# First stage of a two-block transformer kernel: where x is loaded, squared, summed and copied by token

### What is the reference?

```python
mod   = silu(c) @ w_mod + b_mod            # 1024 -> 6144; the first 2048 are needed first
sh1, sc1, ... = split(mod, 6)
mod_c = silu(c_ctx) @ w_mod + b_mod
hc = modulate(ctx, g_mix, csh1, csc1)      # modulate = rmsnorm(a, g) * (1 + scale) + shift
hx = modulate(x,   g_mix, sh1,  sc1)
...
q, k, v, it, lf, o = mlstm_inputs(hx, w_in, b_gate)     # queries first
...
x = x + ga1 * y                            # x itself is needed again, by token
```

### What was edited?

- SP: the constants are loaded behind chunk 3, and XF behind chunk 6, between it and the two halves of chunk 7.
- ACT: the squares of x stand between the two halves of chunk 7. The `mrow` copies come before the first half of chunk 8, and Ln and Exp behind it. Two groups of x (0 and 1) are copied by token behind chunk 10, ahead of the squares of ctx.
- DVE: no pairs of squares of x, and no copy of x among the modulation chunks. Groups 2 and 3 of x are copied by token behind the rests of chunk 9, ahead of the coefficients of ctx.
- PE: the statistic of x is summed over all eight tiles of squares, behind all eight modulation chunks and ahead of the transposes of `mrow`. All four groups of x are transposed behind those, into banks 0, 1, 2 and 6. The four filling products go away. The wait for the x copies moves ahead of the keys.

```diff
-        def dve_first_pairs(dve):
...
         def pe_first_stat(pe):
-            pe.wait_ge(s_pair, 1)
-            for j in range(2):
+            for j in range(DT):
+                if j % 4 == 0:
+                    pe.wait_ge(s_sq, j + 4)
                 ins = mm(bank[7][:, 0:SEQ], ones, SQF[:, j], j == 0)
             ins.then_inc(s_stat, 1)
...
-        X_BANKS = (4, 5, 6, 0)
+        X_BANKS = (0, 1, 2, 6)
...
             for k in range(DT):
-                if k == 4:
-                    pe.wait_ge(s_in[6], 16)
-                    pe.wait_ge(s_in[3], 16)
-                    for n in range(3):
-                        turn_x(n)
-                    pe_first_stat(pe)
...
-            pe.wait_ge(s_ln, 1)
+            pe.wait_ge(s_in[6], 16)
+            pe_first_stat(pe)
             for g in range(4):
                 pe.wait_ge((s_mrow, s_mrow2)[g // 2], g % 2 + 1)
...
-            turn_x(3)
-            pe.wait_ge(s_xc, 3)
-            pe_fill(pe, 3, ident, XF[:, 0], 4)
+            pe.wait_ge(s_in[3], 16)
+            for n in range(4):
+                if n == 3:
+                    pe.wait_ge(s_mm0, 1)
+                turn_x(n)
             pe_first_chunks(pe, U["x1"], c)
...
             pe.wait_ge(s_lo, c + 3)
-            pe.wait_ge(s_mm0, 1)
             gates(1, hhi, hlo)
+            pe.wait_ge(s_xc, 4)
             keys(0, 0)
...
-            for j in range(4):
+            for j in range(DT - 1):
                 halves_of(j)
+            act_first_half(act, DT - 1)
             act_first_squares(act)
-            x_tokens(0)
-            halves_of(4)
-            x_tokens(1)
-            for j in range(5, 8):
-                halves_of(j)
-            act_rstd(act, N_X1, D)
-            act_first_half(act, c)
+            act_second_half(act, DT - 1)
             for g in (2, 3):
...
+            act_first_half(act, c)
+            act_rstd(act, N_X1, D)
             act_second_half(act, c)
             act_first_half(act, c + 1)
...
             act_split(act, c + 2)
+            x_tokens(0)
+            x_tokens(1)
             act_squares(act, N_CTX, lambda j: XC[:, j], lambda j: (s_in[2], 16), False)
...
-            x_tokens(3)
...
-                if j == 3:
-                    dve_first_pairs(dve)
-                    dve.wait_ge(s_xt, 3)
-                    nc.vector.tensor_copy(xrow(1, 0), bank[X_BANKS[2]][:]).then_inc(s_xc, 1)
...
             dve_halves(dve, c + 1)
+            for n in range(2, 4):
+                dve.wait_ge(s_xt, n + 1)
+                nc.vector.tensor_copy(xrow(*GROUPS[n]), bank[X_BANKS[n]][:]).then_inc(s_xc, 1)
             link(dve, nc.vector.tensor_tensor(modc[:], pm[:, 1], cols[:, 0:FIRST_MODS], ALU.add))
...
             chunks(0, 4)
+            sp.dma_start(con[:, 0:2 * P], const_d[:, 0:2 * P]).then_inc(s_in[6], 16)
+            chunks(4, 7)
             sp.dma_start(XF[:], xT).then_inc(s_in[3], 16)
-            sp.dma_start(con[:, 0:2 * P], const_d[:, 0:2 * P]).then_inc(s_in[6], 16)
-            chunks(4, 8)
+            chunks(7, 8)
```

More of the change, by code:

```diff
@@ L545, in pe_ctx_stat @@
         def pe_ctx_stat(pe):
-            pe.wait_ge(s_pair, 2)
+            pe.wait_ge(s_pair, 1)
             for j in range(2):
@@ L1412, in pe_lstm @@
                 for m in range(4 * g, 4 * g + 4):
-                    ins = nc.tensor.transpose(bank[7][:, SEQ + 4 * m:SEQ + 4 * m + 4], mrow[:, m * P:(m + 1) * P],
+                    ins = nc.tensor.transpose(bank[6][:, 4 * m:4 * m + 4], mrow[:, m * P:(m + 1) * P],
                                               ident[0:4, 0:4])
             ins.then_inc(s_mT, 1)
-            turn_x(3)
-            pe.wait_ge(s_xc, 3)
-            pe_fill(pe, 3, ident, XF[:, 0], 4)
+            pe.wait_ge(s_in[3], 16)
[3 more added lines that the diff above has]
+                turn_x(n)
             pe_first_chunks(pe, U["x1"], c)
@@ L1449, in values @@
                 pe_wide(pe, c + 5 + j, 4 * (j % 2), [bank[b + 4 * (j // 2)][:] for b in range(4)], his, los)
-            pe.wait_ge(s_xc, 4)
             values(0)
@@ L1716, in dve_lstm @@
             nc.vector.tensor_reduce(CG[:, 0:2 * FIRST_MODS],
-                                    bank[7][:, SEQ:SEQ + 4 * FIRST_MODS].rearrange("p (m t) -> p m t", t=2), AX.X, ALU.add)\
+                                    bank[6][:, 0:4 * FIRST_MODS].rearrange("p (m t) -> p m t", t=2), AX.X, ALU.add)\
                 .then_inc(s_mm0, 1)
```

### What does the profiler show before the change?

One profiled execution on the slowest core, in us unless ns is written; L12 is line 12 of the kernel. 1 busy time (PEld: TensorE's weight loads), 2 busy tenths in 40 slices (PEclk: granted clock), 3 DMA queues, 4 the chain that ended last, 5 costly groups with the idle time before them and its releaser, 6 DMA issues.

```text
span 1358.8 us, 18999 instructions
## 1 busy us (share of the span) xinstructions
PE 1338.1 (98%) x7406; PEld 1155.9 (85%) x7406; DVE 1122.8 (83%) x1659; ACT 779.3 (57%) x1145; POOL 12.9 (1%) x28
## 2 busy tenths in 40 slices
PE   8999999999999999999999999999999999999998
PEld 5988978888878888889878888888888897888886
DVE  7978787998989988879789888889887798796652
ACT  7722857676376555474475555476553757755542
POOL 0000000000000000000000000000000000000000
PEclk9999999999999999999999999999999999999999
DMA  9778445865949878777449879768889652575561
GB/s 377 285 241 302 152 157 188 297 245 199 381 185 325 298 285 330 299 259 272 165 182 329 291 287 335 292 244 319 296 283 386 218 202 93 220 264 190 192 217 33
DMA packets 64936, 343.57 MB, mean 253 GB/s; under 512 B 7408, under 2 KB 9920, under 8 KB 36688
## 3 DMA queue, kind: packets, MB, share of 16 engines
q1 hardware_dynamic: 62448, 335.35, 67.7%
q0 software_dynamic: 2224, 6.86, 1.5%
q10 hardware_dynamic: 176, 0.16, 0.0%
HBM read 341.25 MB, written 1.09 MB: 252 GB/s over the span
## 4 chain that ended last, share of the span: by engine, by line
PE 89%; DVE 4%; ACT 3%; DMA 2%; issue 1%; SPq 0%; ACTq 0%; DVEq 0%
PE bank L336 88%; DMA raw<-w_stream 2%; ACT T L836 1%; ACT rstd L738 1%; PE bank L693 1%; DVE wlo L332 1%; DVE X L930 0%; ACT whi L301 0%; PE bank L1136 0%; DVE SGC L911 0%; DVE wlo L287 0%; ACT whi L275 0%; DVE XN L871 0%; PE bank L2495 0%; DVE QR L2338 0%
## 5 line engine op out<-in xcount | busy, mean ns | idle before, releaser
L336 PE MATMUL bank<-hh,whi 128*128 128x512 f32 (+1 forms) x2160 | 484.6, 364 | 1.2 <-ACT SGC L1209 0.5
L332 DVE TENSOR_TENSOR wlo<-raw,whi 128x2048 fp32r<-128x2048 f32 x197 | 450.1, 2287 | 35.3 <-ACT whi L301 35.2
L301 ACT ACTIVATE whi<-raw 128x2048 fp32r<-128x2048 f32 x197 | 376.8, 1915 | 128.7 <-DMA raw<-w_stream 79.7
L336 PEld LDWEIGHTS bank<-hh,whi 128*128 128x128 f32 x2160 | 380.4, 189 | 60.9 <-issue 1.8
L336 PE MATMUL bank<-hh,wlo 128*128 128x256 f32 x1896 | 289.4, 283 | 0.0
L336 PEld LDWEIGHTS bank<-hh,wlo 128*128 128x128 f32 x1896 | 261.4, 191 | 8.2
L336 PE MATMUL bank<-whi,hid_hi 128*128 128x512 f32 x440 | 172.0, 391 | 0.0
L336 PE MATMUL bank<-wlo,hid_hi 128*128 128x512 f32 x440 | 171.3, 389 | 0.0
L336 PE MATMUL bank<-whi,hid_lo 128*128 128x512 f32 x440 | 171.3, 389 | 0.0
L1026 DVE SCALAR_TENSOR_TENSOR mring<-mring,con 128x1024 f32<-128x1024 f32 x107 | 130.2, 1220 | 15.7 <-DMA mring<-m_stream 15.7
L1223 ACT ACTIVATE GU<-bank 128x512 f32<-128x512 f32 x100 | 59.1, 591 | 104.8 <-PE bank L336 104.8
(11 more groups left out here) (344 smaller groups left out, 1418.6 us busy)
## 6 DMA issues: line engine op xcount, KB each, us to landing
raw<-w_stream SPq DMA_DIRECT2D x217, 1024.0 KB, 5.5
mring<-m_stream SPq DMA_DIRECT2D x139, 512.0 KB, 5.0
cb<-m_stream SPq DMA_DIRECT2D x53, 512.0 KB, 5.6
con<-gate_rows POOLq DMA_DIRECT2D x8, 512.0 KB, 7.1
raw<-w_stream SPq DMA_DIRECT2D x4, 512.0 KB, 7.4
con<-const_d SPq DMA_DIRECT2D x1, 1472.0 KB, 14.9
XF<-xT SPq DMA_DIRECT2D x1, 1024.0 KB, 13.3
XC<-ctxT SPq DMA_DIRECT2D x1, 1024.0 KB, 10.1
```

What stands on the lines that cost most here:

```text
L301: nc.scalar.activation(w_hi(c, 0, CW), raw[:, c % RAW_SLOTS], ACT.Copy).then_inc(s_hi, 1)
L332: nc.vector.tensor_tensor(w_lo(c, 0, CW), raw[:, c % RAW_SLOTS], w_hi(c, 0, CW).bitcast(f32), ALU.subtract).then_inc(s_lo, 1)
L336: return nc.tensor.matmul(out, lhsT, rhs, start=start, stop=True, skip_group_check=True)
```

### How long did it take before?

| what | value |
|---|---|
| time, median of 3 runs | 1362.35 us (1361.59 to 1362.79) |
| the profiled execution, its own time | 1360.7 us |
| its span, first to last instruction | 1358.8 us |
| PE busy in the span | 1338.1 us (98%) |
| DVE busy | 1122.8 us (83%) |
| ACT busy | 779.3 us (57%) |

### Faster or slower?

New time over old: 1.0046, so close to no change.

| kernel | median | executions | against before |
|---|---|---|---|
| before | 1362.09 us | 1360.0 to 1363.48 (6) | |
| changed | 1368.78 us | 1366.34 to 1370.1 (6) | 1.0046, 95% interval [1.0035, 1.0057] |

The change costs 6.7 us, where 5.75 was forecast (1368.78 us against 1368.1). The profiled execution of the changed kernel took 1368.04 us, with a span of 1366.1 (before 1358.8).

What follows compares the result with a forecast made beforehand. TensorE bounds the kernel, running without a gap from 43.43 us, so delays ahead pass to the end. First hhi +4.5 and gates +1.25 sum to 5.75 us, on 1362.35 giving 1368.1 us; range 1365.6 to 1371.9.

Steps and rivals of the forecast that it cites:

- both terms: First hhi 4.5 us later through statistic and ScalarE's order; gates 1.25 us later through VectorE's copies of x.
- Loads: Chunks 4 to 6 land about 2.5 us sooner, chunk 7 and all behind as before; nothing gained at modulation's end.
- Last half of chunk 7: ScalarE's order replaces VectorE's backlog as what decides; TensorE starts this half at 31.4 instead of 30.74, +0.65 us.
- The statistic: Sixteen TensorE instructions ahead of the mrow transposes take 3.45 us, ending at 36.1; all on the path, Ln waits.
- free statistic: Statistic costs nothing, ScalarE's order alone remains: first hhi +2.4 us; as a rival 1366.0 us, chance 0.08.
- ScalarE behind the statistic: Ln, Exp and two halves queue behind the sum; first hhi at 38.9 instead of 34.42, +4.5 us; VectorE's way 38.3.
- Work that costs nothing: Sixteen x transposes (1.9 us) fit TensorE's 2.9 us wait for the first hlo; removed filling products and pairs gain nothing.
- Copies: Two VectorE copies of x (1.28 us) delay chunk 10's rest, so TensorE waits +1.25 us at gates; bounds 0 to 2.4.
- The clock: Rival: clock falls at pauses ahead of the statistic, instructions 0.44 apart, 3.6 us more, 1371.7 us; chance 0.15.
- a sign of being wrong: In the changed profile, the statistic's instructions on TensorE coming 0.44 us apart would show the prediction wrong.
- The other place: Clock may fall in TensorE's queries behind the transposes; half of their 7.85 us at the lower level costs 3.9 us.
- Not slower: Rival: later stages (100 to 1359 us) take the delay back as TensorE's waits shrink; 1364 us, chance 0.10.

Runs made afterwards that it cites:

- second profile: The changed kernel run once more, unaltered, against the changed kernel: median 1370.69 us, 1.0061 against before.
- load order alone: Changed kernel keeping its load order and x transposes, no filling products; squares, pairs, statistic and ScalarE's order put back, copies on ScalarE behind chunk 11: 1362.14 us, 1.0001.
- moving the halves: Changed kernel with ScalarE's second half of chunk 8 and first half of chunk 9 ahead of Ln and Exp: 1368.42 us.
- pairs experiment: Changed kernel with the pair additions of the squares back on VectorE, TensorE summing two tiles instead of eight: 1365.46 us, ratio 1.0025.
- three parts undone: Changed kernel with filling products on TensorE, pair additions back on VectorE, and x copies on ScalarE behind chunk 11: 1365.93 us.
- copies: Changed kernel with all four x copies by token on ScalarE behind the rounding of chunk 11, none on VectorE: 1369.18 us.
- pure delay: Kernel before with twelve filling products (24 instructions) added on TensorE ahead of the gates: 1366.7 us, 1.0036.
- kept warm: Changed kernel with seven filling products on TensorE ahead of chunk 7's halves (3 and 4): 1368.30 us, ratio 1.0043.

### Why was the prediction right, point by point?

The direction was right, and so was the mechanism of both terms; at the upper clock level, at which the forecast was made, both came out a little smaller than forecast (4.15 for 4.5, 1.09 for 1.25). The second profile agrees step by step:

| step | forecast | measured (second profile) |
|---|---|---|
| PE at the last half of chunk 7 | 31.4 | 31.16 |
| statistic, from and length | 32.5, 3.6 | 32.19, 3.62 |
| Ln | 36.1 | 35.85 |
| first hhi | 38.9 (+4.5) | 38.57 (+4.2) |
| wait at the gates | +1.25 | +1.1 |
| gates | +5.75 | +5.24 |

- *Loads*: right. Chunk 7's first half was rounded at 26.00 (26.2 forecast), and the load order alone measured 1.0001.
- *Last half of chunk 7*: right. The squares between its halves stand at 26.97 and the second half at 28.86, and TensorE begins 0.4 to 0.5 us later than before at either clock level.
- *The statistic*: the row of the filling product gave its price at the upper clock to 0.02 us: 0.216 us between instructions of this float32 type. What it adds is less than its length, since ScalarE still has the `mrow` copies and a half of chunk 8 to do beside it: Ln waits 1.91 us for it in the second profile, where the prediction's own bound for a free statistic left 2.1 (4.5 less 2.4). The Trainium skill's 262 cycles for 256 columns ("TensorE: Matmul & The Clock Gate", Back-to-back issue gap) would have given half of the length. The measurement decides.
- *ScalarE behind the statistic*: it set the first `hhi`, but the way over VectorE was 0.4 us behind, not 0.6, as moving the halves showed. The pairs experiment left 2.9 us, and three parts undone 2.5, beside a bound of 2.4 for a free statistic.
- *Work that costs nothing*: right. Behind the transposes TensorE still waited 0.94 us for the first `hlo`, where 1.0 (2.9 less 1.9) was forecast, and the load-order kernel, with the same transposes and no filling products, took no longer than before.
- *Copies*: 1.09 us against 1.25 at the gates, and shown there by taking them away; in device time the 1.09 is not seen.
- *The clock*: named as a rival at 0.15, this was too little, and instructions of the statistic 0.44 apart, which the prediction had named as a sign of being wrong, came about in the first profile (0.43 until the clock rose). Of the four profiles of kernels with the full statistic and no filling products it fell in two (changed, copies) and stayed in two (changed again, halves first). Where it fell, it cost 2.9 us at the gates (8.16 against 5.24): 2.0 in the statistic (5.65 against 3.62), less than the 3.6 put down, as the clock came back before the statistic ended, and 0.85 in the last half of chunk 7 (1.88 against 1.03), which the prediction had left out. The other place, the queries behind the transposes, showed the fall in another kernel, the one with three parts undone. The Trainium skill (same page, Part 4, PE-mode transpose), by which transposes don't count as busy like matmuls, fits that profile; it fits the pairs profile too, where the clock stayed at the lower level through all 32 transposes and rose at 40.0 us, 0.7 behind the first query product. The changed kernel's own profiles, with the same 32 transposes, kept 1.00 in the queries, so the runs don't settle it.
- *Not slower*: fell. The pure delay passed at 4.4 of 5.1 us, which with a scatter of over a microsecond is not told from all of it. Its mechanism shows in one place, and small: a wait of TensorE of 1.14 us, at 1069 us before, is gone in the first profile (a later wait that shrinks was the prediction's sign for it).

In device time the experiments split the 6.7 us into about two halves. With the pairs back on VectorE 3.35 us are left, so the statistic with what the clock makes of it is worth about 3.3. With three parts undone 3.7 are left, and with ScalarE's order, the squares and the pairs put back as well, none (-0.1): that order is worth the other half. The copies and the lower clock by themselves are shown in the timelines alone; the kernel that kept its clock took hardly less time (1368.3).

That the median came within 0.7 us of the forecast is in part luck. The forecast's 5.75 was a sum for the first stage at the upper clock, which measured 5.24; with the clock down it is 8.2, and in the later stages the profiles ran from a gain of 0.9 to a loss of 4.0 us against before's profiled execution, which was itself 1.4 us below its median. The 6.7 measured is a mixture of these.

How often the clock falls in the statistic was not measured, but the record has each execution's mean granted clock over its whole span, which the fall in the first profile brought to 0.997. It is 0.997 or 0.998 in five of the changed kernel's eleven executions, and in four of the second set's five, the profiled one being the exception at 1.000; in none of the five of the kernel kept warm (in three of the seven with three parts undone, where the profiled falls lie elsewhere), and in four of before's 33 beside the experiments. The four are among the five slowest of their set (1363.16 to 1364.97 us). A mean does not say where in the span the clock fell, but part of the scatter goes with it.

### What carries over to other kernels?

Work that is moved to an idle engine costs what sticks out beside the other ways to the same point, if it stands, in that engine's order, ahead of something on the path: here eight tiles of squares went to TensorE behind the last chunk, and ScalarE waited for 1.91 of their 3.62 us at the upper clock (3.91 of 5.65 where it fell), though TensorE had paused for 3 us just before. Price the moved work with the nearest row of the same shape and type, then follow what is queued behind it on each engine. And where a move leaves pauses ahead of a burst on TensorE, the lower clock is a case with a large chance (here two profiles of four) and its own price, not an edge of the range.

### What did the runs show of the hardware that was not expected?

- The granted clock fell to 0.50 at two pauses of only 1.42 and 1.64 us with 1 us of products between them (0.8 us into the second), and with the same pauses in another execution of the same code it stayed at 1.00 (statistic 5.65 against 3.62 us). With seven filling products in these pauses it stayed at 1.00 in the one profile, and the five executions, with mean clocks of 0.999 and 1.000, lie within 0.9 us.
- The clock also fell far behind the change, near 395 and 1074 us in one execution, and TensorE's busy time behind the gates was 3.3 us longer there than before.
- The clock reads 1.00 from the start of the span, but the trace of before has no record of it ahead of 11.7 us. Up to there the products of the first chunk come 0.43 us apart, and from 12.4 us on 0.23: the first stage starts at the lower level, as the prediction read from the first fill.
- Executions of the same code differ by 4 us in the stages behind the change, in good part at the boundaries between them: in the window shown above TensorE idled 0.00 us in one profile and 1.87 in the next.
